# Expert results by token and rank, one fetch, a layer loop written out: a two-layer encoder with experts on one core

## The diff under test

- **Results.** `expert_rows` is gone. POOL scatters the rows of `ysb` itself (`scatter_rows`), each to row `rank * 512 + token` of `y_rows`; empty slots have an index out of bounds. The index `slot_row` comes from the slot map, whose second table is twice as wide. ACT's write in `copy_y` is gone, and so are `base`, `where`, `idx` and `wpass` in the routing.
- **Fetch.** After the last pass ACT waits for the scatters and issues eight plain loads, `yg[m] <- y_rows[m * 128 : ...]`, to eight places in SBUF. Before that it makes the high part of the next layer's first weights.
- **Layer loop.** It is a Python loop now; `l` is a constant. The loop over passes stays.
- **Sums and normalization.** `combine(l, c)` of a chunk stands between the `norm_chunk` of others, in the next layer's text; `low_part` of the first weights comes before them.
- **Low part of hT.** POOL's subtraction is gone: ACT writes high part and copy of both halves (`norm_high`), DVE subtracts straight from PSUM (`norm_low`). TensorE waits for these.

The diff without context, unchanged helpers and address constants, indentation cut:

```diff
@@ -103,7 +105,7 @@
-expert_rows = nc.dram_tensor("expert_rows", [NE * BLK, D], F32, kind="Internal").ap()
+y_rows = nc.dram_tensor("y_rows", [2 * T, D], F32, kind="Internal").ap()
@@ -139,8 +142,8 @@
-idx = sb("idx", [P, 16], I32)
-slot_token = sb("slot_token", [P, PAIRS], I32)
+slot_map = sb("slot_map", [P, 2 * PAIRS], I32)
+slot_token, slot_row = slot_map[:, 0:PAIRS], slot_map[:, PAIRS:]
@@ -185,14 +188,15 @@
-RT_, _ = take(2 * C * PAIRS)
-R_, _ = take(2 * C * PAIRS)
+RT_, _ = take(4 * C * PAIRS)
+R_, _ = take(4 * C * PAIRS)
-yg_, _ = take(2 * C * D, at=SLOTS_A)
+yg_at = [bias_at + m * D for m in range(7)] + [ctok_at + C * N_TOK]
+assert yg_at[6] + D <= vB_at and yg_at[7] + D <= wq_at
@@ -401,9 +402,9 @@
-with sp.Fori(0, L) as l:
+for l in range(L):
-        return w[bass.ds(l, 1)].rearrange("a r n -> (a r) n")
+        return w[l:l + 1].rearrange("a r n -> (a r) n")
@@ -525,7 +526,9 @@
-with pool.Fori(0, L) as l:
+for p in range(2):
+    pool.dma_start(y_rows[p:p + 1, 0:H], rel_bias[0:1, :]).then_inc(y_out[p], 16)
+for l in range(L):
@@ -533,13 +536,7 @@
-    for c in range(C):
-        tok = slice(c * P, (c + 1) * P)
-        pool.wait_ge(hT_act, l * 8 + c + 1)
-        pool.wait_ge(hT_dve, l * 8 + c + 1)
-        pool.tensor_tensor(hT_in[1][:, :, tok], hT[:, :, tok], hT_in[0][:, :, tok], ALU.subtract).then_inc(hT_low_ready, 1)
-    with pool.If(l < 1):
+    if l == 0:
@@ -618,23 +615,28 @@
+    def scatter_rows(n, done):
+        pool.wait_ge(y_act, done * PAIRS + n + 1)
+        pool.wait_ge(y_dve, done * PAIRS + n + 1)
+        pool.nop(nofuse=True)
+        pool.indirect_dma_start(out=y_rows, out_offset=bass.IndirectOffsetOnAxis(ap=slot_row[:, n:n + 1], axis=0),
+                                in_=ysb[:, n % 2, :], in_offset=None,
+                                bounds_check=2 * T - 1, oob_is_err=False).then_inc(y_out[n % 2], 16)
-        for n in range(2, PAIRS):
-            gather_tokens(n, seen)
-        for n in range(2):
-            pool.wait_ge(y_out[n], seen * (8 * PAIRS) + 8 * PAIRS + 16)
-        pool.wait_ge(where_ready, seen + 1)
-        pool.nop(nofuse=True)
-        for m in (k * C + c for c in range(C) for k in range(2)):
-            pool.indirect_dma_start(out=yg[:, m, :], out_offset=None, in_=expert_rows,
-                                    in_offset=bass.IndirectOffsetOnAxis(ap=idx[:, m:m + 1], axis=0)
-                                    ).then_inc(yg_in[m], 16)
-        pool.wait_ge(yg_used, seen * 8 + 9)
+        gather_tokens(2, seen)
+        pool.wait_ge(rows_ready, seen + 1)
+        for n in range(PAIRS + 1):
+            if n + 3 < PAIRS:
+                gather_tokens(n + 3, seen)
+            if n >= 1:
+                scatter_rows(n - 1, seen)
@@ -656,28 +658,36 @@
-def norm_copy(ns, c, split=False):
+def norm_copy(ns, c):
-    copied = act.activation(hT[:, 0:4, tok], ps, ACT.Copy)
-    if split:
-        copied = act.activation(hT_in[0][:, 0:4, tok], ps, ACT.Copy)
-    copied.then_inc(hT_act, 1)
+    act.activation(hT[:, 0:4, tok], ps, ACT.Copy).then_inc(hT_act, 1)
+def norm_high(l, c):
+    tok = slice(c * P, (c + 1) * P)
+    ps = [bank[(2 * c + i) % 4][:, :].rearrange("p (k t) -> p k t", k=4) for i in range(2)]
+    for i in range(2):
+        act.wait_ge(hT_ps, l * 16 + 2 * c + i + 1)
+        act.activation(hT_in[0][:, 4 * i:4 * i + 4, tok], ps[i], ACT.Copy)
+        act.activation(hT[:, 4 * i:4 * i + 4, tok], ps[i], ACT.Copy).then_inc(hT_high, 1)
-for n in range(2):
-    act.dma_start(expert_rows[n * P:(n + 1) * P, 0:P], ident).then_inc(y_out[n], 16)
-with act.Fori(0, L) as l:
+for l in range(L):
-        act.wait_ge(x_in[c], 16)
+        if l == 0:
+            act.wait_ge(x_in[c], 16)
-    high_part(in_parts[0], in_in[0], l * 16 + 16)
-    for c in range(C):
-        norm_copy(l * 2, c, split=True)
-    act.wait_ge(hT_ps, l * 16 + 8)
+        if l >= 1 and c >= 1:
+            norm_high(l, c - 1)
+    if l == 0:
+        high_part(in_parts[0], in_in[0], 16)
+        for c in range(C - 1):
+            norm_high(l, c)
+    norm_high(l, C - 1)
@@ -814,9 +824,6 @@
-        act.wait_ge(y_act, done + n + 1)
-        act.wait_ge(y_dve, done + n + 1)
-        act.dma_start(expert_rows[n * P:(n + 1) * P, :], ysb[:, n % 2, :]).then_inc(y_out[n % 2], 16)
@@ -838,6 +845,14 @@
+    if l + 1 < L:
+        high_part(in_parts[0], in_in[0], l * 16 + 32)
+    for p in range(2):
+        act.wait_ge(y_out[p], act.snap(passes_before) * (8 * PAIRS) + 16)
+    act.nop(nofuse=True)
+    for m in (k * C + c for c in range(C) for k in range(2)):
+        act.dma_start(yg[m], y_rows[m * P:(m + 1) * P, :]).then_inc(yg_in[m], 16)
@@ -862,13 +876,30 @@
-def norm_evac(ns, c, split=False):
+def norm_evac(ns, c):
-    copied = dve.tensor_copy(hT[:, 4:8, c * P:(c + 1) * P], bank[i % 4][:, :].rearrange("p (k t) -> p k t", k=4))
-    if split:
-        copied = dve.tensor_copy(hT_in[0][:, 4:8, c * P:(c + 1) * P], bank[i % 4][:, :].rearrange("p (k t) -> p k t", k=4))
-    copied.then_inc(hT_dve, 1)
+    dve.tensor_copy(hT[:, 4:8, c * P:(c + 1) * P], bank[i % 4][:, :].rearrange("p (k t) -> p k t", k=4)).then_inc(hT_dve, 1)
+def norm_low(l, c):
+    tok = slice(c * P, (c + 1) * P)
+    for i in range(2):
+        dve.wait_ge(hT_high, l * 8 + 2 * c + i + 1)
+        k = slice(4 * i, 4 * i + 4)
+        low_ = dve.tensor_tensor(hT_in[1][:, k, tok], bank[(2 * c + i) % 4][:, :].rearrange("p (k t) -> p k t", k=4),
+                                 hT_in[0][:, k, tok], ALU.subtract)
+    low_.then_inc(hT_dve, 1)
+def combine(l, c):
+    for k in range(2):
+        m = k * C + c
+        dve.wait_ge(yg_in[m], l * 16 + 16)
+        dve.scalar_tensor_tensor(out=x[:, c, :], in0=yg[m], scalar=weight[:, k, c:c + 1], in1=x[:, c, :],
+                                 op0=ALU.mult, op1=ALU.add)
+        dve.drain()
+    dve.drain().then_inc(layer_done, 1)
@@ -886,15 +917,19 @@
-with dve.Fori(0, L) as l:
+for l in range(L):
-    for c in range(C):
-        norm_chunk(l * 2, c)
-        if c == C - 1:
+    if l >= 1:
+        low_part(l, 0, in_parts[0])
+    for c in range(C + 2):
+        if l >= 1 and c < C:
+            combine(l - 1, c)
+        if 1 <= c <= C:
+            norm_chunk(l * 2, c - 1)
+        if l == 0 and c == C:
-        if c >= 1:
-            norm_evac(l * 2, c - 1, split=True)
-    norm_evac(l * 2, C - 1, split=True)
+        if c >= 2:
+            norm_low(l, c - 2)
@@ -1087,12 +1122,10 @@
-    step(dve.tensor_tensor(prod, picked, iota[:, 0:NE].unsqueeze(1).unsqueeze(1).broadcast_to([P, 2, C, NE]), ALU.mult))
-    step(dve.tensor_reduce(base, prod, AX.X, ALU.add))
-    step(dve.tensor_scalar(base, base, float(BLK), None, ALU.mult))
-    step(dve.tensor_tensor(RT, halves[:, :, :, :, 0], halves[:, :, :, :, 1], ALU.add))
-    dve.tensor_tensor(RT, RT, token.unsqueeze(1).unsqueeze(3).broadcast_to([P, 2, C, PAIRS]), ALU.mult)
+    step(dve.tensor_tensor(RT[:, :, :, 0:PAIRS], halves[:, :, :, :, 0], halves[:, :, :, :, 1], ALU.add))
+    step(dve.tensor_tensor(RT[:, :, :, PAIRS:], RT[:, :, :, 0:PAIRS], slot_dest.unsqueeze(3).broadcast_to([P, 2, C, PAIRS]), ALU.mult))
+    dve.tensor_tensor(RT[:, :, :, 0:PAIRS], RT[:, :, :, 0:PAIRS], token.unsqueeze(1).unsqueeze(3).broadcast_to([P, 2, C, PAIRS]), ALU.mult)
@@ -1111,34 +1144,18 @@
-        dve.tensor_tensor(R_hot, RT, valid.unsqueeze(3).broadcast_to([P, 2, C, PAIRS]), ALU.mult)
+        dve.tensor_tensor(R_hot, RT, valid.unsqueeze(3).broadcast_to([P, 2, C, 2 * PAIRS]), ALU.mult)
-        step(dve.tensor_tensor(where, base, rank, ALU.add))
-        step(dve.tensor_tensor(where, where, valid, ALU.mult))
-        dve.tensor_copy(idx[:, 0:8].rearrange("p (k c) -> p k c", k=2), where)
-        dve.tensor_tensor(wpass, weight, valid, ALU.mult)
-        dve.drain().then_inc(where_ready, 1)
-        dve.tensor_scalar(slot_token[:, :], bank[6][:, 0:PAIRS], NOWHERE, None, ALU.add).then_inc(slots_ready, 1)
+        dve.tensor_scalar(slot_token, bank[6][:, 0:PAIRS], NOWHERE, None, ALU.add).then_inc(slots_ready, 1)
+        dve.tensor_scalar(slot_row, bank[6][:, PAIRS:2 * PAIRS], NO_ROW, None, ALU.add).then_inc(rows_ready, 1)
-    def combine(passes_done, done):
-        for c in range(C):
-            for k in range(2):
-                m = k * C + c
-                dve.wait_ge(yg_in[m], passes_done * 16)
-                dve.scalar_tensor_tensor(out=x[:, c, :], in0=yg[:, m, :], scalar=wpass[:, k, c:c + 1], in1=x[:, c, :],
-                                         op0=ALU.mult, op1=ALU.add).then_inc(yg_used, 1)
-                dve.drain()
-            if done is not None:
-                dve.drain().then_inc(done, 1)
@@ -1159,15 +1176,17 @@
-            combine(seen, None)
-            dve.drain()
+            for p in range(2):
+                dve.wait_ge(y_out[p], seen * (8 * PAIRS) + 16)
-    combine(dve.snap(passes_before), layer_done)
-for c in range(C):
-    norm_chunk(2 * L, c, perm=False)
+for c in range(C + 1):
+    if c < C:
+        combine(L - 1, c)
```

(33 more changed lines are left out.)

16 lines of the change are left out of this document (7 added, 9 removed).

## The computation

```
for l in range(2):
    h = rms_norm(x, ln_mix[l])
    z = h @ w_in[l]                      # q, kv, gates: 3488 columns
    y_a = latent attention of 8 heads; y_b = banded attention of 8 heads
    x = x + (sigmoid(g_a) * (y_a @ w_oa) + sigmoid(g_b) * (y_b @ w_ob)) @ w_out
    h = rms_norm(x, ln_ffn[l])
    group = best of 4; two best of its 8 experts; gate = p(group) * softmax(two)
    x = x + sum over the two experts e of gate_e * (silu(h @ w_gate[e]) * (h @ w_up[e])) @ w_down[e]
y = rms_norm(x, ln_final)
```

## The kernel as it stood

| | us |
|---|---|
| median of 3 runs | 1448.42 |
| profiled execution | 1446.48 |
| its span, first to last instruction | 1444.6 |
| PE busy | 1166.2 (81%) |
| PEld busy | 731.1 (51%) |
| DVE busy | 475.3 (33%) |
| ACT busy | 372.2 (26%) |
| POOL busy | 210.3 (15%) |

### Its profile

The page is one execution under the profiler, slowest core; times in us unless marked ns, Lnnn a source line. Parts: engine busy times, 40 slices in busy tenths (PEclk is TensorE's granted clock), DMA queues, the critical chain, the costliest instruction groups (busy, mean ns, idle before and its releaser), DMA issues.

```text
span 1444.6 us, 15469 instructions
## 1 busy us (share of the span) xinstructions
PE 1166.2 (81%) x5438; PEld 731.1 (51%) x5438; DVE 475.3 (33%) x687; ACT 372.2 (26%) x743; POOL 210.3 (15%) x206
## 2 busy tenths in 40 slices
PE   4998879999956977887269988899999388877771
PEld 3975557777742322222058755577777333222220
DVE  6245553343350111000382355434343401001104
ACT  4315652222111111111232257423221111111102
POOL 4222530000001000000250235200000100000002
PEclk9999999999977999999769999999999689999996
DMA  8503003332089999999812030043311999999975
GB/s 271 179 1 88 1 1 114 98 99 70 30 334 391 392 417 417 417 418 413 282 33 89 1 88 1 2 144 88 88 59 45 393 357 419 418 418 418 417 301 203
DMA packets 126658, 303.81 MB, mean 210 GB/s; under 512 B 13776, under 2 KB 75984, under 8 KB 110192
## 3 DMA queue, kind: packets, MB, share of 16 engines
q1 hardware_dynamic: 111824, 259.53, 47.6%
q0 software_dynamic: 9856, 26.33, 5.2%
q10 hardware_dynamic: 4896, 16.91, 2.9%
HBM read 287.90 MB, written 25.31 MB: 217 GB/s over the span
## 4 chain that ended last, share of the span: by engine, by line
PE 46%; DMA 15%; issue 10%; SPq 7%; DVE 6%; ACT 3%; PEld 3%; PEldq 3%; DVEq 2%; POOL 2%; ACTq 1%; POOLq 0%
PE bank L1180 44%; DMA arena<-w_up 12%; SPq L477 5%; PEldq L1464 3%; PEld bank L1180 2%; SPq L483 2%; PE bank L1302 1%; DMA arena<-token_rows,slot_token 1%; ACT arena L766 1%; POOL arena L634 1%; DVE arena L862 1%; DVEq L857 1%; DMA arena<-expert_rows,idx 1%; PEld bank L1429 1%; DVE small L994 1%
## 5 line engine op out<-in xcount | busy, mean ns | idle before, releaser
L1180 PE MATMUL bank<-arena 128*64 128x512 f32 (+5 forms) x1730 | 417.5, 560 | 107.7 <-DMA arena<-w_up 62.0
L1180 PEld LDWEIGHTS bank<-arena 128*64 128x64 f32 (+2 forms) x1730 | 172.9, 159 | 320.1 <-issue 193.6
L1180 PE MATMUL bank<-ring,arena 128*64 128x512 f32 (+2 forms) x640 | 141.4, 549 | 24.2 <-DMA ring<-w_up 18.1
L1151 DVE TENSOR_TENSOR arena<-arena,bank 128x256 f32<-128x256 f32 x32 | 13.5, 421 | 333.6 <-ACT arena L830 333.6
L1180 PE MATMUL bank<-hT_gate_low,w_chunk_high 128*128 128x512 f32 x256 | 103.5, 404 | 3.6 <-issue 3.2
L1180 PEld LDWEIGHTS bank<-ring,arena 128*64 128x64 f32 (+1 forms) x640 | 54.8, 154 | 101.4 <-issue 77.8
L1180 PE MATMUL bank<-hT_gate_high,w_chunk_high 128*128 128x512 f32 x256 | 101.8, 398 | 0.0
L1180 PE MATMUL bank<-hT_gate_high,w_chunk_low 128*128 128x512 f32 x256 | 101.8, 398 | 0.0
L830 ACT ACTIVATE arena<-bank 128x256 f32<-128x256 f32 x32 | 12.3, 384 | 322.9 <-PEq L1442 322.9
L611 POOL DMA_INDIRECT arena<-token_rows,slot_token x32 | 31.9, 996 | 421.1 <-PE bank L1429 384.4
L578 POOL TENSOR_TENSOR arena<-arena,small 128x1024 f32<-128x1024 f32 x32 | 61.3, 1915 | 145.4 <-DVE small L978 145.4
(11 more groups left out here) (193 smaller groups left out, 1747.9 us busy)
## 6 DMA issues: line engine op xcount, KB each, us to landing
arena<-w_gate SPq DMA_DIRECT2D x44, 1024.0 KB, 23.7
arena<-w_up SPq DMA_DIRECT2D x44, 1024.0 KB, 24.7
arena<-w_down SPq DMA_DIRECT2D x44, 1024.0 KB, 23.9
ring<-w_gate SPq DMA_DIRECT2D x20, 1024.0 KB, 24.0
ring<-w_up SPq DMA_DIRECT2D x20, 1024.0 KB, 24.6
ring<-w_down SPq DMA_DIRECT2D x20, 1024.0 KB, 23.7
ring<-w_in SPq DMA_DIRECT2D x36, 512.0 KB, 6.0
expert_rows<-arena ACTq DMA_DIRECT2D x32, 512.0 KB, 7.7
```

The lines of the kernel that those rows point to most:

```text
L1180: return pe.matmul(out, lhsT, rhs, start=first, stop=last)
```

## On the chip

Run time went down by 2.2%.

The changed kernel takes 1416.44 us (median of 4 runs, 1414.64 to 1418.84), the kernel before 1448.09 on the same chip: ratio 0.978 (0.977 to 0.980), 31.7 us less.

What follows compares the result with a forecast made beforehand. The prediction took the transfer stream to bound the expert stage, and single-step chains the way between layers. Its terms, -9.8 - 0.9 - 1.5 - 8.3 - 0.9 + 0 - 2 = -23.4, gave 1423.1, by the runs' median 1425 us; range 1410 to 1438.

Steps and rivals of the forecast that it cites:

- rival (a): Expert stage: the engines share the scatter evenly, the stage 2 x 4.9 us shorter still, 1415; chance 0.17.
- Stream: Expert stage: half-row scatters replace full writes, 4.9 us saved a layer, 9.8 in all, bounds 0 and 19.6.
- Unrolling: Layer loop: some 25 register instructions on the chain go, 0.08 us each: -2 (0 to -4).
- Between the layers: From ysb ready to layer 1's first product: scatter, plain loads, then unbroken DVE work; -8.3 us (-11.0 to -6.7).
- End: End of layer 1: same tail with nothing loaded, -0.9 us (bounds -2.3 to +1).
- Start: Start of layer 0: faster split of the first weights but a later queue place on DVE, 0 us.
- Routing: Routing: three steps for `base` go, one step and a doubled R_hot come; -0.75 us a layer, -1.5 in all.
- Tail of the pairs: Last pair: ACT no longer waits for DVE's copy and issues the write before copying hidT; -0.9 us in all.
- (b): Expert stage: the stream gets no shorter, by its slowest engine or rows costing double when scattered; 1435, chance 0.18.
- (c): Expert stage: the scatter lands so late that ysb isn't free; slower, 1470 at a 34 us landing; chance 0.03.
- Rival (d): Between the layers: plain fetch no faster than GpSimd's transfers; with the scatter at 8.1 us, 2.3 later, 1427; chance 0.05.

Runs made afterwards that it cites:

- experiment 4: The changed kernel with the scatters moving all 128 rows, empty slots going to spare rows that are not fetched: 1426.09 us, ratio 0.9845.
- experiment 1: The kernel before with its layer loop unrolled on all five engines and nothing else: 1438.89 us, ratio 0.9935.
- exp. 5: The changed kernel with each expert's slots dealt out evenly to the DMA engines by another constant: 1408.84 us, ratio 0.9721.
- exp. 6: The changed kernel with each expert's assignments packed, eight to a DMA engine, same rows and bytes: 1439.17 us, ratio 0.9942.
- exp. 8: The changed kernel scattering all 128 rows and with its slots dealt out evenly: 1425.81 us, ratio 0.984.
- experiment 9: The changed kernel with all eight sums before the normalizations, between the layers and at the end: 1418.18 us, ratio 0.9801.
- experiment 10: The changed kernel with the low half's subtraction back on GpSimd, sums still interleaved: 1417.04 us, ratio 0.979.
- experiment 11: The changed kernel with all eight sums first and the low half's subtraction back on GpSimd: 1421.29 us, ratio 0.9819.
- 12: The changed kernel with slots dealt out evenly and layer 1's first token product between the transposes of chunks 1 and 2: 1404.03 us, ratio 0.9703.
- experiment 7: The kernel before with slots dealt out evenly and its write of results split into two transfers of 64 rows: 1452.46 us, ratio 1.0023.

## Looking back

### Why the prediction was right, and where it was off

The forecast was 1425, a gain of 23.4 us; 31.7 was measured. Direction and places were right, and the result lies within the range. The time alone would point to rival (a), at 1415, and that would be a wrong reading: the stage did not gain (a)'s 19.6 us. The 8 us that are missing come for the most part from two other terms, the unrolling and the way between the layers.

**Stream: the size was right, in part by luck.** Forecast -9.8; the undo (experiment 4) gives 9.65, of which 8.3 lie in the streams; the rest of what each stream lost against before is about what the unrolling takes from it (1.4 and 1.6 us in experiment 1). The middle between the bounds was a choice without a row. Its reason, unevenly loaded engines that keep a part of an even share's 9.8 us a layer, has held; that the part is one half follows from nothing in the prediction. By the Trainium skill (DMA: Bandwidth & Descriptors, The descriptor swizzle) each engine serves eight fixed partitions of a transfer to all 128. The runs agree, also for transfers that skip rows, as the same bytes in other partitions moved the time from 1408.8 to 1439.2. What I had wrong is that the heaviest engine is the only bound. By those partition sets and the routing of these inputs the rows of the heaviest engine in 15 pairs, gathered and scattered, stand beside the length of the stream like this:

```
kernel                       heaviest engine, rows   bytes of rows      stream, us (layer 0, layer 1)
dealt out          (exp. 5)       134, 134            half and half       266.6, 264.8
changed kernel                    170, 178            half and half       269.9, 270.3
packed             (exp. 6)       240, 240            half and half       280.6, 280.5
full, dealt out    (exp. 8)       187, 187            half and full       273.4, 273.1
full rows          (exp. 4)       205, 209            half and full       273.4, 275.1
before                            205, 209            half and full       275.3, 276.5
```

At equal bytes the stream grows with the heaviest engine, 0.09 to 0.13 us a row at first and 0.15 to 0.17 above 170, near the 0.16 of experiment 4's expectation. At full rows it stands at the sum's bound, 417 to 418 GB/s, and 18 to 22 rows less on the heaviest engine gave nothing by the runs. So the kernel before was at the sum's bound, the halved rows lowered that, and the heaviest engine took over. The traces bear this out at the stream's end: in the last 10 us before the landing the DMA share is 0.94 and 0.84 in the changed kernel, 1.01 in both layers with the slots dealt out, and 0.52 and 0.45 with them packed. Most of rival (a)'s further 9.8 us is what the dealt-out slots get (7.6). The row counts are worked out from the inputs, not read from a trace.

**Unrolling: this step failed.** "My estimate is some 25 of them on the chain, 0.08 each: -2 (0 to -4)" was measured at -9.35, of which the loop's head (2.78) was in my boundary term: -6.6, outside the bounds. I counted waits on the chain of one execution and priced each at its own 0.08. With 970 instructions less, TensorE's loop (3.4 us) and the other four (6.3) show that 25 times 0.08 was too little. Whether more of them were on the path or each cost more than its 0.08, and which they were, stays open, since the chain names only the last releaser.

**Between the layers: a mis-sized landing.** Forecast 36.8 us from ysb to the first product, measured 33.3. The scatter was to take 6.5 beside the loads of w_in and took 3.82 (-2.7). One profile says little here: a scatter of half the rows at this place took 3.40 to 5.00 in experiments 5, 9, 10, 11 and 12, and the way from ysb to the first product 34.1 in experiment 5 and 35.6 in 9; so the term was too large by 1.5 to 3.1. The DVE's work was put at 18.0 and took 17.0. The first sum to the first reciprocal took 6.3 where I had 5.5. Three parts were exact: 3.7 from the landing to the first rows, the normalizations at 2.06, the weights' split under the scatter. My reason for the normalizations, GpSimd's missing subtraction, is shown by experiment 11, but it needs a second condition: the interleaving would have kept the two apart as well (experiment 10). The interleaving itself is worth 0.7 us at each place by single profiles and nothing that the runs can tell (experiment 9).

**The small terms.** End -0.9, measured -2.0, as the scatter landed in 3.21. Start 0, measured -0.1. Routing -1.5: out products to slot map -1.1 and -0.7, of which the unrolling has 0.4 and 0.2. Tail of the pairs -0.45 in each layer: from the last weights to ysb -0.4 and +1.0. The 32 products behind the last weights took 8.78 in both layers after, 8.49 and 7.09 before, at granted clocks of 0.81 after, 0.83 and 1.00 before; without them both layers show -0.7.

Rivals (b) and (c) fall: the stream got shorter, and no copy waited for ysb. Rival (d) put the scatter at 8.1; it took 3.8 and 3.2.

### What to carry to other kernels

When a stream of transfers is the bound, ask for two numbers: the sum over the engines and the load of the heaviest one. Skipping half of the rows halves their cost only if the rows that stay are spread over the partitions, and here a permuted constant did that for nothing. Look at the last 10 us of the stream too: within the full stream the changed kernel and experiment 5 had the same rate (416 and 417 GB/s), and their streams differ by 3.3 and 5.5 us. A rolled loop that is run twice cost more than its head here (9.35 us, of which 2.78): measure it by unrolling alone, since a chain of single waits shows too little of it. Before crediting an edit, undo it alone and together with its neighbour: two choices that each keep the same pair of operations apart look worthless when they are undone one by one.

### What the runs showed of the hardware that I had not expected

- Within the full stream the total over the engines stood at 416 to 418 GB/s with full and with halved rows, evenly or not, and fell to 401 only with the packed slots; uneven rows showed in the last 10 us, at 377 and 344 GB/s in the changed kernel.
- A two-input operation on DVE takes 2.06 beside GpSimd's memset, and 3.82 to 4.20 beside GpSimd's two-input subtraction.
- An indirect scatter of half its rows landed in 3.8 us beside the first loads of the next layer (the DMA engines 73% busy in those 4 us; 3.4 to 5.0 in five more profiles), and in 3.2 with nothing beside it.
- The 32 products behind the last weights took 7.1 us at a granted clock of 1.00 and 8.8 at 0.81, a mix of the two levels; such stretches made up 2.0 and 1.7 of the 3.5 and 3.4 us by which the tails of experiment 7 grew.
